# A decoder layer on eight cores: packing the last projections ahead of the recurrence's tail and starting w_out behind them

**Profiler page.** How to read it: one execution, slowest core, us unless ns; L and a number is a source line. 1 busy time by engine, 2 the same in 40 slices (tenths; PEclk the granted TensorE clock), 3 DMA queues, 4 the chain that set the end, 5 groups by cost and what they waited for, 6 DMA issues and landing times.

```text
span 856.2 us, 11392 instructions; the slowest of 8 cores (850.8 to 856.2 us)
## 1 busy us (share of the span) xinstructions
PE 716.2 (84%) x4472; PEld 430.4 (50%) x4472; DVE 284.0 (33%) x723; ACT 222.3 (26%) x570; POOL 42.0 (5%) x113
## 2 busy tenths in 40 slices
PE   5799999999999999999998998665666666666676
PEld 4596978879697887969544332111111111111123
DVE  6665564746556474655413100000000000000002
ACT  6443534625353462534311010000000000000001
POOL 1020100101010010101000000000000000000000
PEclk9999999999999999999998999999999999999998
DMA  8999856563745656374799999999999999999993
GB/s 264 336 309 341 269 159 231 141 234 115 229 148 159 230 145 224 116 241 145 222 332 334 339 343 332 345 344 345 326 345 345 345 320 348 344 348 322 345 345 121
DMA packets 34522, 231.85 MB, mean 271 GB/s; under 512 B 4653, under 2 KB 5045, under 8 KB 7333
## 3 DMA queue, kind: packets, MB, share of 16 engines
q1 hardware_dynamic: 33013, 227.43, 77.7%
q0 software_dynamic: 1312, 3.65, 3.4%
q10 hardware_dynamic: 144, 0.04, 0.0%
HBM read 228.62 MB, written 2.49 MB: 270 GB/s over the span
## 4 chain that ended last, share of the span: by engine, by line
PE 46%; DMA 42%; ACT 5%; DVE 3%; issue 2%; SPq 1%; ACTq 0%
PE psum L837 27%; DMA raw<-in_w_gate_up 19%; DMA raw<-in_w_down 16%; PE psum L841 7%; PE psum L843 6%; PE psum L842 6%; DMA raw_states<-in_w_down 4%; DMA raw<-in_w_in 3%; ACT sg L615 2%; ACT whi L437 2%; SPq L508 1%; DVE dec L1181 1%; DVE kn L1181 1%; SPq L515 0%; DVE wlo L443 0%
## 5 line engine op out<-in xcount | busy, mean ns | idle before, releaser
L837 PE MATMUL psum<-raw,u 128*36 128x512 f32 x656 | 155.2, 603 | 70.6 <-DMA raw<-in_w_gate_up 67.4
L841 PE MATMUL psum<-u_hl,whi 128*128 128x276 f32 x512 | 162.0, 316 | 4.7 <-DVE wlo L443 4.7
L843 PE MATMUL psum<-u_hl,wlo 128*128 128x276 f32 x512 | 148.9, 291 | 0.0
L842 PE MATMUL psum<-u_hl,whi 128*128 128x276 f32 x512 | 148.4, 290 | 0.0
L837 PEld LDWEIGHTS psum<-raw,u 128*36 128x36 f32 x656 | 34.4, 113 | 187.9 <-DMA raw<-in_w_gate_up 120.8
L841 PEld LDWEIGHTS psum<-u_hl,whi 128*128 128x128 f32 x512 | 97.4, 190 | 13.9 <-issue 7.8
L842 PEld LDWEIGHTS psum<-u_hl,whi 128*128 128x128 f32 x512 | 97.4, 190 | 0.0
L843 PEld LDWEIGHTS psum<-u_hl,wlo 128*128 128x128 f32 x512 | 96.9, 189 | 0.0
L837 PE MATMUL psum<-raw,fh 128*36 128x512 f32 x304 | 72.3, 599 | 28.9 <-DMA raw<-in_w_down 28.8
L1181 DVE TENSOR_SCALAR gu_rows<-psum,r_ffn 36x512 f32<-36x512 f32 x11 | 8.3, 757 | 247.5 <-PE psum L837 247.5
L443 DVE TENSOR_TENSOR wlo<-raw,whi 128x1024 fp32r<-128x1024 f32 x64 | 80.7, 1266 | 9.7 <-ACT whi L437 9.7
(11 more groups left out here) (252 smaller groups left out, 750.8 us busy)
## 6 DMA issues: line engine op xcount, KB each, us to landing
raw<-in_w_gate_up SPq DMA_DIRECT2D x82, 1024.0 KB, 33.2
raw<-in_w_in SPq DMA_DIRECT2D x64, 1024.0 KB, 7.8
raw<-in_w_down SPq DMA_DIRECT2D x37, 1024.0 KB, 33.5
raw<-in_w_out SPq DMA_DIRECT2D x16, 1024.0 KB, 6.6
raw_states<-in_w_down SPq DMA_DIRECT2D x6, 1024.0 KB, 33.3
raw_states<-in_w_gate_up SPq DMA_DIRECT2D x6, 1024.0 KB, 33.5
x_t<-in_x_t SPq DMA_DIRECT2D x4, 552.0 KB, 8.5
bcast<-gate_rows POOLq DMA_DIRECT2D x7, 202.5 KB, 6.5
```

Of the source, the lines that this page charges most:

```text
L837: return pe.matmul(out, a, b, start=start, stop=stop, skip_group_check=True)
L841: pe.matmul(out, w_high, u_hl[:, k, 0, :], start=start, stop=False)
L842: pe.matmul(out, w_high, u_hl[:, k, 1, :], start=False, stop=False)
L843: return pe.matmul(out, w_low, u_hl[:, k, 0, :], start=False, stop=stop)
```

**Timings so far.**

| | before |
|---|---|
| median of 3 runs | 853.92 us |
| the profiled execution | 858.03 us, span 856.2 us on its slowest core |
| TensorE busy | 716.2 us (84%) |
| VectorE busy | 284.0 us (33%) |
| ScalarE busy | 222.3 us (26%) |
| one low part of half a unit (L443), mean | 1266 ns |
| one high part of half a unit (L437), mean | 1048 ns |
| moved by DMA | 231.85 MB, mean 271 GB/s |
| chain that ended last | PE 46%, DMA 42%, ACT 5%, DVE 3% |

**Task.**

```
u = rmsnorm(x); proj = u @ w_in              # columns of two head groups, mLSTM and gated DeltaNet
A = strict_lower(beta * (k k^T) * decay)     # DeltaNet, per head, chunkwise
Wv = solve(I + A, beta * (v - eG * (k @ S))) # triangular solve
o = eG * (q @ S) + (q k^T * decay) @ Wv;  S = exp(GL) * S + k^T @ Wv
s = (q k^T) * W; num = s @ v + inter * (q @ C)   # mLSTM, per head
h = num / max(|sum(s) + inter * (q @ n)|, exp(-m));  C = dC * C + (wL * k)^T @ v
mix = concat(rmsnorm(h) * sigmoid(mo), rmsnorm(o) * silu(gz))
x = x + rmsnorm(mix @ w_out)
x = x + rmsnorm((silu(g) * up) @ w_down),  g, up = rmsnorm(x) @ w_gate_up      # hidden width 5632
```

**Change tried.** The counts of parts between the steps change in the last two rounds. In the round with the last head's projections all 40 parts stand ahead of w0, and the 13 places behind it hold the first 13 half units of w_out. The last round starts at half unit 13 and has the counts of ROUND halved downwards instead of upwards. VectorE's take of the last projection (MV), which stood at the end of the round, moves ahead of w0. The part numbers at which ScalarE and VectorE do their other work stay, and with them the work lands at other steps.

```
-LAST_ROUND = [(x + 1) // 2 if isinstance(x, int) else x for x in ROUND]
-ROUNDS = [ROUND] * (H - 1) + [LAST_ROUND]
+DENSE_ROUND = ["ss", 3, "kk", "trk", 3, "p1", 2, "q1", 3, "p2", 2, "q2", 4, "p3", 2, "q3", "trv", "m_trk", "m_sc", 3,
+               "p4", 2, "q4", 5, "p5", 2, "q5", "m_trv", 4, "p6", 2, "q6", "m_num", 3,
+               "w0", 1, "s1", 1, "x1", 2, "w1", 1, "s2", 1, "x2", 2, "w2", 1, "o", 1, "st", 1, "m_st", 2, "ms", "m_tro"]
+LAST_ROUND = [x // 2 if isinstance(x, int) else x for x in ROUND]
+ROUNDS = [ROUND] * (H - 2) + [DENSE_ROUND, LAST_ROUND]
+OUT_AHEAD = sum(x for x in DENSE_ROUND if isinstance(x, int)) - DONE[MV]
...
-                steps, part = round_steps(h), 0
+                steps, part = round_steps(h), OUT_AHEAD if last else 0
...
-                    for part in range(part, min(part + x, 2 * (KT - 2) if last else DONE[MV])):
+                    for part in range(part, min(part + x, 2 * (KT - 2) if last else DONE[MV] + (OUT_AHEAD if h == H - 2 else 0))):
                         if last:
                             out_part(part // 2, part % 2)
+                        elif part >= DONE[MV]:
+                            out_part((part - DONE[MV]) // 2, (part - DONE[MV]) % 2)
...
-                             (33, lambda: take(h + 1, MK)), (99, lambda: take(h + 1, MV))]
+                             (33, lambda: take(h + 1, MK)), (99 if h + 2 < H else DONE[MV], lambda: take(h + 1, MV))]
```

**Estimate beforehand.** The weight stream bounds the kernel behind the last projections, so their end counts: 4.5 - 1.4 - 0.7 = 2.4 us earlier, 853.9 - 2.4 = 851.5 us, range 849.6 to 853.9.

**Outcome.** The edit hardly moved the run time (-0.37%).

The kernel with the change takes 851.46 us, the median of seven runs; beside it, on the same chip, the kernel before took 854.57 us. The ratio is 0.9963, interval 0.9953 to 0.9973, so the change brings 3.2 us (2.3 to 4.0). The profiled execution took 851.74 us, with a span of 850.0 us on core 5. That of before was a high one (858.03 us), so the 6 us between the two spans are not the change's. Core 1 is shown here, the core of the rows of before.

A forecast was written before the change was run, and what follows sets the result against it.

The forecast's parts named there:

- What bounds the kernel: Behind the last projections the weight stream runs at full rate, so the time depends on how early their last product ends.
- The steps moved behind the last projection: Steps behind the numerator, dearest the mLSTM state products, cost about 4.5 us of TensorE, the most the last projection can gain.
- The new waits: In the round with the last projections, waits on ScalarE's and VectorE's fixed orders take off 1.4 and 0.7 us.
- the second half of the last unit's low part: Comes behind the copy of p6 and a projection's take, with one 0.77 us part to hide it: about 1.4 us lost.
- crowded convolution work: Near q3 and q4, the crowded work may cost another 0.7 us.
- The head start carried one to one to the end: The last projection comes 2.4 us earlier and the kernel's end moves earlier by the same 2.4 us.
- The slack of the last round: w_out's last slots may come some 17 us late at no cost, 15 us after the shift.
- The clock: The last round, with 15 filler parts instead of 28, may show gaps or a lower clock, but has room.

**Why the prediction was right in its number and wrong in two of its terms.**

**What bounds the kernel.** The prediction said that the time is set by how early the last projection ends, since the weight stream runs at its full rate from then to the end. That is the main cause, and it is shown by moving that moment both ways. With the change the last projection product starts 4.66 us earlier in its round (45.02 instead of 49.68 us), and the kernel takes 851.46 instead of 854.57 us. Against the kernel before beside it (the moment from one profiled execution each, as a mean of the cores):

| what was changed | last projection | time, us |
|---|---|---|
| three parts held back behind the steps | 9.2 us later | +8.4 (+6.1 to +10.6) |
| old counts, thirteen half units of w_out ahead, thinned last round | as before | -0.1 (-1.2 to +0.9) |
| the change, first and second measurement | 4.66 us earlier | -3.2 (-4.0 to -2.3), -2.8 (-4.0 to -1.7) |
| the packing alone, nothing of w_out ahead | 4.66 us earlier | -4.3 (-5.6 to -3.1) |
| the change, six of the eight parts of one projection unit left out | 6.5 us earlier | -5.4 (-6.4 to -4.3) |

The half units of w_out behind the projections, the other half of the change, bring nothing: alone they leave the time where it was, and the packing without them brings all of it. What they do is to fill gaps of TensorE, which is not the limit there; without them core 1's clock fell to 0.53 at 410 to 420 us, and the kernel was no slower for it.

**The steps moved behind the last projection.** The prediction put them at 4.5 us of TensorE. Read from before's timeline in the same way, product start to product start, they come to 4.6 us. This term was right.

**The new waits: the first failed step.** The prediction took off 1.4 us for the second half of the last unit's low part and 0.7 us for crowded convolution work, so that the last projection would come 2.4 us earlier. It came 4.66 us earlier. The wait for the low part is there, with 1.04 us. TensorE's row at 399.71 us, with "[1.04 <-DVE wlo L447]", shows it, and VectorE's timeline shows the copy, the take of 0.43 us and the low part of 1.21 us ahead of it:

```profile
397.88 0.29 DVE L1187 COPY pb<-psum 128x128 f32<-128x128 f32 x1 [3.27 <-PE psum L841]
398.09 0.43 DVE L1187 TENSOR_TENSOR km<-psum,r_all 128x276 f32<-128x276 f32 x1
398.44 1.21 DVE L447 TENSOR_TENSOR wlo<-raw,whi 128x1024 fp32r<-128x1024 f32 x1
```

The crowding cost nothing: no other wait stands in that round ahead of the last product. And a gain was not counted. Before, TensorE waited 0.68 us in this round for the normalised keys, with two parts to hide them; with three parts that wait is gone. 4.6 + 0.7 - 1.0 is 4.3 us, and the last 0.4 us is spread over the round in pieces that were not traced further. The row of before is

```profile
365.23 0.84 PE L837 MATMUL psum<-kn 128*128 128x128 f32 x6 [0.68 <-DVE kn L1181]
```

**The head start carried one to one to the end: the second failed step.** The prediction let the end move by as much as the last projection. Of 4.66 us, 3.2 us arrived, and 2.8 us in the second measurement; both intervals end below 4.66. The cause stays open. One candidate is seen in the two traces. The steps that moved behind the last projection also finish the head's states, whose two stores of 128.5 KB go out at 409.2 us before, ahead of the last projection's end at 412 us while DMA waits for slots, and at 421.9 us after, behind that end at 404.3 us and inside the stream. At 338 GB/s that would be 0.8 us, an estimate that leaves 3.9 us, within the first interval. No run moves the stores alone, and one speaks against them: with the packing alone they stand inside the stream too, 12 us behind the last projection, and the gain was 4.3 us (3.1 to 5.6). Nor do the traces show the loss: from the last projection to the end of the span the profiled executions took 444.5 us before and 442.7 us after in the mean of the cores, but single cores lie between 441.0 and 446.3 us. So the rest may be partly or wholly scatter.

The two misses went against each other: 2.4 us were forecast from a head start of 2.4 us, and 3.2 us came from one of 4.66 us. The number lay inside the range for a reason that the prediction did not have. That the time of 851.46 us falls on the forecast 851.5 us is luck in part: the forecast also started from 853.9 us for the kernel before, the median of three executions, where seven gave 854.57 us.

**The slack of the last round.** The prediction said that w_out may end some 15 us late before it costs anything. The end of w_out moved from 99.1 to 106.0 us behind the start of the round with the last projections, and no cost of it shows: with w_out's half units ahead and the old counts it moved to 103.3 us with no change of time, and with the packing alone to 107 us with the whole gain. With all fifteen half units at the end of the last round the kernel took 877.27 us against 862.55, and the stream stopped 47 us behind the last projection for 17.8 us. From that stop the change's slack can be estimated. It came at the slot of w_out's seventh unit. The stream then wants one slot of w_out every 3.1 us (1.05 MB at 338 GB/s), and the slot of w_out's last unit comes nine units later, 47 + 9 x 3.1 = 75 us behind the last projection. The change has w_out done 61 us behind it (106.0 - 45.0), so that some 14 us are left there. This estimate and the forecast agree. The slots in the middle have less: on core 1, whose last projection starts at 404 us, the change issues the unit behind w_out's twelfth at 458.5 us, where by the same count that slot is wanted at 404 + 47 + 5 x 3.1 = 467 us.

**The clock.** The prediction allowed for a lower clock in a last round with less filler. It did not come: the granted clock stays 1.00 in the windows from 400 to 460 us on every core, with TensorE of core 1 busy 7.6 to 10 us of 10. It came where the filler was taken out: with the packing alone the bare end of the round had 0.53 on core 1, and with the last round bare TensorE was busy 6.84 us at 430 to 440 us at a clock of 0.59, then at 0.50 for thirty microseconds. By the Trainium skill ("TensorE: Matmul & The Clock Gate", Part 1) the clock has the two levels of 1.2 and 2.4 GHz, throttled is the default and activity releases it; this trace agrees, with 0.50 in the bare stretch and 0.86 at 470 to 480 us, where w_out's products follow.

**What to carry to other kernels.**

Where a stream of weights takes over at some event and runs to the end, look for the last instruction that holds it back, and move behind that instruction all that the stream does not need, up to the slack of the slots that it fills; thinner fillers later cost nothing until a slot is wanted. What is moved behind it brings its own transfers along: look whether stores that went out in an idle time now stand in the stream. Their price was estimated here at 0.8 us and not shown. Keep some filler between the steps of a serial chain even where its engine is not the limit, as the clock fell to about half over the bare steps in three of the runs, and in two of them the stream had to wait for what came behind.

**What the runs showed that was not expected.**

A stretch without filler costs more than its gaps: the last three projection parts came 9.2 us later than before instead of 4.8 us, with a granted clock of 0.52 at 410 to 420 us; and with w_out's half units all at the end of the last round the stream stopped for 17.8 us instead of 9.

The busy time alone does not tell which clock a stretch gets: with six parts of a projection unit left out TensorE was busy 8.62 us of 10 on two cores at 380 to 390 us, at a granted clock of 0.73 on one and 1.00 on the other.

DMA moves more than the stream's rate on a core whose neighbour has stopped. Near the stop, core 0 of the run with the late half units had, in windows of 1 us:

```profile
451.00:452.00 1.00, 1.00 (x6) 0.80 (x5) 0.47 (x2) 0.39 (x2) 0.00 (x0) 0.50 1.04 418
452.00:453.00 1.00, 0.62 (x4) 0.43 (x4) 0.29 (x1) 0.14 (x1) 0.00 (x0) 0.50 0.97 410
...
454.00:455.00 1.00, 1.00 (x6) 1.00 (x5) 0.28 (x1) 0.00 (x0) 0.00 (x0) 0.50 0.39 164
```

and core 1, each in its own time:

```profile
449.00:450.00 1.00, 1.00 (x7) 0.80 (x6) 0.49 (x2) 0.00 (x0) 0.00 (x0) 0.50 1.05 319
450.00:451.00 1.00, 0.98 (x5) 0.79 (x4) 0.01 (x1) 0.54 (x2) 0.00 (x0) 0.50 0.26 98
...
452.00:453.00 1.00, 1.00 (x7) 1.00 (x7) 0.30 (x1) 0.00 (x0) 0.00 (x0) 0.50 0.00 0
```

Core 1 stops at 450 us, and from 451 us core 0 moves 410 to 418 GB/s. The pairs 2 and 3, 4 and 5, 6 and 7 show the same: cores 3, 4 and 7 stop first and stay at 385 GB/s or less from 446 us on, and cores 2, 5 and 6 reach 410 to 434 GB/s in the microseconds that follow (459 in one window of core 6). This takes it that the cores' times, each from its own start, run nearly together. Against these stand 336 to 344 GB/s in the long stretches, with the same busy share of about 1.0; a full share does not mean that the engines move all they can. The Trainium skill ("Perfetto Trace Analysis", Roofline) gives 358 GB/s as a core's share when both cores of a pair draw on the memory, and more for one that draws alone, up to about 435 GB/s by its 16 engines. This trace agrees, with the rates on either side of 358.
